# SSD stage: the odd heads' causal mask as an added triangle on VectorE, the even heads' mask on GpSimd behind the squares, weight halves half a slab sooner

## What was changed

VectorE builds a triangle never_up (0 where the mask keeps, -1e30 elsewhere) once and adds it to the diagonal blocks of every odd head; GpSimd's select stays for the even heads and moves behind the squares, three pairs ahead. In ScalarE's list the high half of the next weight slab comes in even pairs between the two heads' exponentials. In VectorE's list the low half comes in odd pairs, between the masks of the odd head and its product.

```diff
+    never_up = at("never_up", [P], f32, 15 * K)
...
             def exponentials(hd):
-                act.wait_ge(sem("row_masked"), hd + 1)
+                if hd % 2:
+                    act.wait_ge(sem("odd_masked"), hd // 2 + 1)
+                else:
+                    act.wait_ge(sem("row_masked"), hd // 2 + 1)
...
                 if pair + 1 < XS_T:
-                    for hd in (2 * pair + 2, 2 * pair + 3):
-                        exponentials(hd)
-                if pair % 2:
+                    exponentials(2 * pair + 2)
+                if pair % 2 == 0:
                     weight_head(SLAB0["z"] + pair // 2 + 2)
+                if pair + 1 < XS_T:
+                    exponentials(2 * pair + 3)
...
+            def odd_masked(hd):
+
+                dve.wait_ge(sem(f"row_in{hd % len(p2)}"), 16 * (hd // len(p2)) + 16)
+                wide, near = diagonals(p2[hd % len(p2)], 0)
+                add = never_up[:].unsqueeze(1).to_broadcast([P, 2, P])
+                do(dve.tensor_tensor(wide, wide, add, ALU.add))
+                do.tell(dve.tensor_tensor(near, near, add, ALU.add), "odd_masked", hd // 2 + 1)
+
+            dve.wait_ge(sem("x_spilled"), 16)
+            do(dve.tensor_scalar(never_up[:], keep_up, -1.0, 1e30, ALU.add, ALU.mult))
             weight_tail(SLAB0["z"] + 1)
+            odd_masked(1)
...
                 gate(pair)
-                if pair % 2 == 0 and pair:
-                    weight_tail(SLAB0["z"] + pair // 2 + 1)
                 if pair % 4 == 3 and pair + 1 < XS_T:
                     scores_copied(pair // 4 + 1)
                 if pair + 1 < XS_T:
                     weighted_scores(2 * pair + 2)
+                    odd_masked(2 * pair + 3)
+                if pair % 2:
+                    weight_tail(SLAB0["z"] + pair // 2 + 2)
+                if pair + 1 < XS_T:
                     weighted_scores(2 * pair + 3)
             gated_pair(XS_T - 1)
-            weight_tail(SLAB0["gates"] + 1)
...
-            for hd in range(4):
+            for hd in (0, 2, 4):
                 row_masked(hd)
             for pair in range(XS_T):
-                if pair + 2 < XS_T:
-                    row_masked(2 * pair + 4)
 
                 pool.wait_ge(sem("ys_made"), pair + 1)
                 do.tell(pool.tensor_tensor(xbc[:, pair, :], zt[pair % 2][:], xbc[:, pair, :], ALU.mult), "z_used", pair + 1)
-                if pair + 2 < XS_T:
-                    row_masked(2 * pair + 5)
                 do(pool.tensor_tensor(group_square(pair), xbc[:, pair, :], xbc[:, pair, :], ALU.mult))
                 if pair % 4:
                     total = group_total(pair // 4)
                     do.tell(pool.tensor_tensor(total, total, group_square(pair), ALU.add), "square_added", pair - pair // 4)
+                if pair + 3 < XS_T:
+                    row_masked(2 * pair + 6)
```

More of the change, by code:

```diff
@@ L1789, in row_masked @@
                 do.tell(pool.affine_select(near, near, [[0, 2], [1, P]], ALU.is_ge, never, base=0, channel_multiplier=-1),
-                        "row_masked", hd + 1)
-            for hd in range(4):
+                        "row_masked", hd // 2 + 1)
+            for hd in (0, 2, 4):
                 row_masked(hd)
             for pair in range(XS_T):
-                if pair + 2 < XS_T:
-                    row_masked(2 * pair + 4)
                 pool.wait_ge(sem("ys_made"), pair + 1)
                 do.tell(pool.tensor_tensor(xbc[:, pair, :], zt[pair % 2][:], xbc[:, pair, :], ALU.mult), "z_used", pair + 1)
-                if pair + 2 < XS_T:
-                    row_masked(2 * pair + 5)
                 do(pool.tensor_tensor(group_square(pair), xbc[:, pair, :], xbc[:, pair, :], ALU.mult))
```

## What the kernel has to compute

```python
xbc = jax.nn.silu(causal_depthwise_conv(xbc, conv_w, conv_b))
xs, bm, cm = jnp.split(xbc, ...)
a_cum = jnp.cumsum(dt * a)
seg = a_cum[..., :, None] - a_cum[..., None, :]
decay_in = jnp.exp(jnp.where(causal, seg, -jnp.inf))
scores = jnp.einsum('bclgn,bcsgn->bcgls', cc, bc)
y = jnp.einsum('bcgls,bcgels,bcsgep->bclgep', scores, decay_in, xc)
y = (y + xs * d_skip[:, None]) * jax.nn.silu(z)
y = rms_norm(y by groups) 
```

## Baseline

| | |
|---|---|
| median of 3 runs | 1666.03 us (1665.68 to 1666.28) |
| the profiled execution's own time | 1667.77 us |
| span of its records | 1666.0 us |
| PE busy | 1635.8 us, 98% |
| DVE busy | 1098.8 us, 66% |
| ACT busy | 736.6 us, 44% |
| POOL busy | 258.5 us, 16% |
| granted clock | 0.999 |

### One profiled run, no edit

The page is one execution under the profiler, slowest core; times in us unless marked ns, Lnnn a source line. Parts: engine busy times, 40 slices in busy tenths (PEclk is TensorE's granted clock), DMA queues, the critical chain, the costliest instruction groups (busy, mean ns, idle before and its releaser), DMA issues.

```text
span 1666.0 us, 20328 instructions
## 1 busy us (share of the span) xinstructions
PE 1635.8 (98%) x7871; PEld 1313.4 (79%) x7871; DVE 1098.8 (66%) x1378; ACT 736.6 (44%) x971; POOL 258.5 (16%) x243
## 2 busy tenths in 40 slices
PE   6999999999999999999999999999999999999999
PEld 3888778888898887887666788886688888888887
DVE  2888878544575576877777865548868886642464
ACT  3443334222374236546676433538822454531241
POOL 0005100050220000001899200004600000000000
PEclk9999999999999999999999999999999999999999
DMA  9544322222222232225555222220032222222222
GB/s 386 200 186 177 142 77 101 83 95 102 101 102 101 99 129 82 100 78 201 196 204 182 76 101 74 95 101 26 2 114 89 101 102 101 86 91 101 101 101 101
DMA packets 30224, 195.33 MB, mean 117 GB/s; under 512 B 3376, under 2 KB 3856, under 8 KB 9904
## 3 DMA queue, kind: packets, MB, share of 16 engines
q1 hardware_dynamic: 26240, 167.66, 27.9%
q10 hardware_dynamic: 3888, 26.38, 4.0%
HBM read 189.66 MB, written 4.36 MB: 116 GB/s over the span
## 4 chain that ended last, share of the span: by engine, by line
PE 82%; DVE 7%; ACT 4%; POOL 4%; issue 1%; DMA 1%; ACTq 0%; SPq 0%; DVEq 0%; POOLq 0%
PE bank L1835 25%; PE bank L1837 24%; PE bank L1836 24%; DVE p L1476 2%; ACT p L458 2%; POOL p L1788 1%; PE bank L2408 1%; PE bank L2434 1%; PE bank L2420 1%; DMA x<-x_in 1%; POOL p L1789 1%; DVE w_lo L994 1%; PE bank L2125 1%; PE bank L2107 1%; POOL xbc L1799 1%
## 5 line engine op out<-in xcount | busy, mean ns | idle before, releaser
L1835 PE MATMUL bank<-h,w_hi 128*128 128x512 f32 (+1 forms) x1152 | 451.0, 392 | 3.7 <-DVE w_lo L994 3.0
L1836 PE MATMUL bank<-h,w_hi 128*128 128x512 f32 (+1 forms) x1152 | 445.1, 386 | 0.0
L1837 PE MATMUL bank<-h,w_lo 128*128 128x512 f32 (+1 forms) x1152 | 445.0, 386 | 0.0
L458 ACT ACTIVATE w_hi<-raw 128x2048 fp32r<-128x2048 f32 (+1 forms) x133 | 247.4, 1860 | 310.7 <-DMA raw<-slabs 301.6
L994 DVE TENSOR_TENSOR w_lo<-raw,w_hi 128x2048 fp32r<-128x2048 f32 (+1 forms) x125 | 291.5, 2332 | 98.2 <-ACT w_hi L458 94.8
L1835 PEld LDWEIGHTS bank<-h,w_hi 128*128 128x128 f32 x1152 | 216.4, 188 | 53.4 <-issue 5.6
L1837 PEld LDWEIGHTS bank<-h,w_lo 128*128 128x128 f32 x1152 | 216.4, 188 | 44.3
L1836 PEld LDWEIGHTS bank<-h,w_hi 128*128 128x128 f32 x1152 | 216.5, 188 | 43.7 <-issue 1.4
L1835 PE MATMUL bank<-a_hi,w_hi 128*128 128x512 f32 x432 | 168.3, 390 | 0.6 <-DVE a_lo L998 0.3
L1837 PE MATMUL bank<-a_hi,w_lo 128*128 128x512 f32 x432 | 168.1, 389 | 0.0
L1836 PE MATMUL bank<-a_lo,w_hi 128*128 128x512 f32 x432 | 168.1, 389 | 0.0
(11 more groups left out here) (403 smaller groups left out, 2523.4 us busy)
## 6 DMA issues: line engine op xcount, KB each, us to landing
raw<-slabs SPq DMA_DIRECT2D x127, 1024.0 KB, 4.8
ada_chunk<-ada ACTq DMA_DIRECT2D x24, 1024.0 KB, 7.0
p<-sum_rows SPq DMA_DIRECT2D x32, 640.0 KB, 5.5
x<-x_in SPq DMA_DIRECT2D x4, 1024.0 KB, 9.3
spill_x<-x SPq DMA_DIRECT2D x1, 2048.0 KB, 10.6
x<-spill_x SPq DMA_DIRECT2D x2, 1024.0 KB, 6.0
out<-x SPq DMA_DIRECT2D x8, 256.0 KB, 2.0
raw<-slabs SPq DMA_DIRECT2D x2, 768.0 KB, 4.2
```

The costliest lines, as they stand in the source:

```text
L458: return act.activation(out, in_, f, **kw)
L1835: pe.matmul(out, w[0], a[0], start=start, stop=False)
L1836: pe.matmul(out, w[0], a[1], start=False, stop=False)
L1837: return pe.matmul(out, w[1], a[0], start=False, stop=stop)
```

## Measured

New time over old: 1.0118, so slower.

The changed kernel takes 1685.43 us (median, 1685.14 to 1686.21), the kernel before 1665.86 us beside it. The ratio is 1.0118, with a 95% interval of 1.0101 to 1.0136.

The account below looks back on a forecast made before the run. VectorE's new loop, 8.0 to 8.8 us a pair plus a 2.1 us scores' copy, makes 34.1 to 37.3 us per four pairs against 35.97, floored by TensorE's 34.2; the middle gives about nothing: 1665 us, range 1659 to 1671.

Parts of the forecast that it names:

- two waits of TensorE in this loop: SSD stage's pair loop: 2.8 us for weight halves and 4.2 us for the gated pair, 7.0 us winnable at most.
- the right order of terms: VectorE's new loop: gated pair 0.76, gate 0.69, even product, two masks, exponentials or weight half, odd product 1.5, handoffs 0.3 us.
- The exponentials that VectorE waits for: VectorE's new loop: the odd head's exponentials follow its mask and take 2.4 us, or a weight half runs in their shadow.
- the sum of the loop: VectorE's loop: 8.0 to 8.8 us a pair; four pairs and one scores' copy (2.1) make 34.1 to 37.3 us.
- the term of the two adds: VectorE's odd-head masks: 256 columns each of an add that takes 1.49 us for 1280, so 0.8 to 0.9 us together.
- the even head's product with the scores: VectorE's loop: this product now meets GpSimd's squares and takes 2.0 to 2.4 us where overlapped, 1.5 alone.
- The strongest slower case: Pair loop: every even product 2.4 us, exponentials exposed; four pairs 37.2 us, kernel 1671 us; slower given 0.26.
- the 2.35 and 1.55 us of the masks in the old loop: GpSimd's two masks, counted at these times in the old loop of VectorE, GpSimd and ScalarE, 35.97 us for four pairs.
- their move: Pair loop: the change pulls the weight halves ahead of TensorE's need; its waits for them sum to 2.8 us.

## Review

### Why the prediction was wrong

**The main cause.** The change made the kernel slower because it put short masking adds on VectorE right where GpSimd squares and sums, and put the odd head's exponentials behind those adds. The loop of four pairs was shared by three engines and took 35.97 us; now VectorE's list and the exponentials that it waits for set it, and it takes 40.89 us. The two adds of a pair take 1.82 us on average (0.935 + 0.882). Only 0.85 of that is their own work; the rest is waiting for GpSimd's square and running sum, since the two engines take turns. In the pairs without a weight half VectorE then stands idle for 2.55 us until the exponentials are done. With GpSimd's squares and sums left out, the adds fell to 0.42 and 0.43 us and the kernel took 1666.1 us. With the adds moved ahead of the even head's product, so that the exponentials run under it, the kernel took 1665.5 us. Either one alone takes back the whole loss: the changed kernel takes 1685.4 us, the kernel before 1665.9. Both act on one sum, VectorE's list with its idle time, which then is 35.7 us for four pairs.

**What held.** The prediction named two waits of TensorE in this loop, 2.8 us for the weight halves and 4.2 us for the gated pair (VectorE's sum of a pair's values and its skip term). It took the first to vanish, and it did; the second rose to 18.2 us. It said that GpSimd's work would leave the loop and that VectorE's list would take its place, in the right order of terms. The two adds were estimated at 0.8 to 0.9 us together; that is what they take undisturbed, 0.85 us with GpSimd's squares left out. The exponentials that VectorE waits for were put at 2.4 us plus handoffs, and took 2.54.

**The step that failed** is the sum of the loop, 34.1 to 37.3 us for four pairs, and in it the term of the two adds. I let GpSimd's work draw out only the even head's product with the scores, and put the adds in at their undisturbed rate. In one round of four pairs (853.57 to 894.46 us) the eight adds took 7.82 us, not 3.2 to 3.6. That difference of about 4.4 us is more than the whole distance from the top of my sum, 37.3, to the measured 40.89 (3.6 us). The even products stayed within the 2.0 to 2.4 us that I had read for a disturbed one (2.41 once, 2.03 three times). With these four products and 7.82 us of adds the same sum gives 41.0 us. With the adds cut to one column per block and all other operations left in their place, four pairs took 36.68 us and the kernel 1669.0 us.

**The strongest slower case was too weak for the same reason.** It took every even product at 2.4 us and came to 37.2 us for four pairs and 1671 us for the kernel. By the prediction's own terms it should have read about 37.7 and 1672 us, which is still far below. The adds stand right behind the even product, while GpSimd's list from the gated pair on is 1.28 + 1.04 + 1.29 us long before any wait; VectorE's operations on two SBUF tiles in that time wait for turns. I should have laid GpSimd's new list against VectorE's new list, operation by operation.

The trace of the kernel before already showed that short operations wait too. GpSimd's two masking operations have the same 256 columns each time, and yet (shortest, median and longest, in ns):

```profile
L1788 POOL TENSOR_SCALAR_AFFINE_SELECT p<-p x32: 408/1545/2343, 755.9 to 909.0; 128x256 f32<-128x256 f32 x32
L1789 POOL TENSOR_SCALAR_AFFINE_SELECT p<-p x32: 408/409/1542, 756.4 to 911.4; 128x256 f32<-128x256 f32 x32
```

The prediction took the 2.35 and 1.55 us of the masks in the old loop as their price, and gave the new adds on VectorE no such wait.

**The weight halves.** The prediction took their move as a gain. With the halves put back to their old places and the mask still on VectorE, the kernel took 1702.5 us; so in the changed kernel they win about 17 us, since the low half fills the wait for the exponentials. With the halves moved and all masks on GpSimd, the kernel took 1671.7 us, 4.7 us more than the kernel before beside it; whether the low half on VectorE or the high half on ScalarE costs that is not shown. They are not the main cause.

**Where the time lies.** From the first gated pair (at 790.45 us before, 793.17 after) to the fifteenth (917.00 and 935.35) the kernels took 126.55 us and 142.18 us, 15.6 us more. Of the 2.7 us at the first, about 1.5 are there before the stage begins, in code that is the same in both, and about as much is gone again by the end; the other 1.3 us arise at the start of the stage. Behind the loop, the last pair's values and the group means took longer. The chain after:

```profile
936.24 3.36 PE bank L2307 x16
939.60 3.43 PE bank L2330 x6
```

Before, they took 2.37 and 2.77 us, so 1.65 us were added there. The three parts sum to 18.5 us, beside 18.4 us between the two profiled spans and 19.6 us between the medians.

### What to carry to other kernels

When an operation with two SBUF operands moves to VectorE, read GpSimd's timeline for the same microseconds and let each short operation end no sooner than the GpSimd operation that it meets; its own width is not its price. When work is moved off one engine of a loop, write down the whole ordered list of the engine that receives it, with the other engines' answers that it waits for: a producer of another engine's work belongs as early in that list as its data allows, and filler belongs behind it. Here the same adds one place earlier were worth 20 us.

### What the runs showed of the hardware

SBUF is the memory that the engines share, PSUM the banks that TensorE writes. VectorE's operations with two SBUF operands and GpSimd's operations took turns as wholes, and the wait is inside the recorded duration. An add of two columns was recorded with 0.88 us beside a GpSimd square and with 0.16 us right after it (when the adds were cut to one column per block); GpSimd's square of 512 columns was recorded with 1.04 us or, when it met VectorE's product of 1.49 us, with 2.17 us. The Trainium skill, on the page "SBUF — State Buffer", section "Who interferes with whom", says that a VectorE instruction with two SBUF inputs contends with a GpSimd instruction that reads SBUF. In the section "SBUF: two separate sides" the Trainium skill adds that whichever of the two starts first holds the shared ports for the whole instruction and the other is fully blocked. This case's traces agree: that add ended at 860.57 us, the square that had begun ahead of it at 860.56. VectorE's gate, with one operand in PSUM, was not held up: it took 0.69 us beside GpSimd's product of 1.28 us.

TensorE's granted clock fell after its longest waits. In the stretch from 856 to 892 us it was 1.00 of full speed before and 0.95 after. TensorE's timeline of the changed kernel in that stretch:

```profile
865.63 4.07 PE L2307 MATMUL bank<-p,xdt 128*64 128x512 f32 x16 [3.13 <-DVE xbc L1461]
...
875.84 2.38 PE L2307 MATMUL bank<-p,xdt 128*64 128x512 f32 x16 [0.47 <-DVE xbc L1461]
```

After a wait of 3.13 us the sixteen matmuls of a pair's values took 4.07 us, at a mean granted clock of 0.58, so mostly at the lower of the two levels (1.2 against 2.4 GHz). After a wait of 0.47 us they took 2.38 us at 1.00. Inside the loop this cost nothing that shows, since VectorE's gated pair never waited for TensorE in the changed kernel. It fits the 1.65 us behind the loop: there the granted clock was 0.75 (936.2 to 943.0 us), and 1.00 in the kernel before (917.9 to 923.0 us). With GpSimd's squares left out, the same matmuls again took 2.37 and 2.77 us. No run changed the clock alone.
